# Two mixer blocks of 128 tokens finished one after the other, ahead of a stage of expert gathers

**Profiler page.** How to read it: one execution, slowest core, us unless ns; L and a number is a source line. 1 busy time by engine, 2 the same in 40 slices (tenths; PEclk the granted TensorE clock), 3 DMA queues, 4 the chain that set the end, 5 groups by cost and what they waited for, 6 DMA issues and landing times.

```text
span 1316.5 us, 14423 instructions
## 1 busy us (share of the span) xinstructions
PE 1160.9 (88%) x5102; PEld 765.6 (58%) x5102; DVE 834.3 (63%) x1802; ACT 451.1 (34%) x1004; POOL 602.8 (46%) x482
## 2 busy tenths in 40 slices
PE   4899999999999989999869789787897888977878
PEld 1688777699978789975634344343443444433333
DVE  5654876354472378665678666766677676777554
ACT  3443223656644566653132122212222122221212
POOL 0575762467787546400435344343443534444440
PEclk9896889999999999999889899898998989898899
DMA  9454133545566444330499999999999999999994
GB/s 383 172 207 169 65 128 128 176 150 186 184 239 248 162 159 144 114 144 33 195 422 421 421 422 420 422 421 421 422 421 421 422 421 421 421 421 421 422 421 191
DMA packets 53463, 381.18 MB, mean 290 GB/s; under 512 B 6032, under 2 KB 6416, under 8 KB 7568
## 3 DMA queue, kind: packets, MB, share of 16 engines
q0 software_dynamic: 36864, 268.45, 49.1%
q1 hardware_dynamic: 15392, 109.06, 22.3%
q10 hardware_dynamic: 1136, 2.76, 0.5%
HBM read 379.20 MB, written 1.05 MB: 289 GB/s over the span
## 4 chain that ended last, share of the span: by engine, by line
PE 41%; DMA 33%; DVE 7%; issue 2%; ACT 2%; POOL 1%; DVEq 0%; POOLq 0%; ACTq 0%
DMA arena<-uv_dram,arena 24%; PE bank L764 14%; PE bank L1362 10%; PE row_bank L764 6%; DMA ring<-uv_dram,arena 6%; PE bank L728 4%; DMA hT<-uv_dram,arena 2%; DMA memT<-uv_dram,arena 2%; DVE gain_rows_in L2547 2%; PE bank L1297 2%; PE row_bank L728 1%; PE bank L1132 1%; PE row_bank L1132 1%; PE bank L1338 1%; POOL arena L1869 1%
## 5 line engine op out<-in xcount | busy, mean ns | idle before, releaser
L1362 PE MATMUL bank<-arena 128*128 128x512 f32 x616 | 306.2, 651 | 71.5 <-ACT arena L1794 70.9
L1883 POOL TENSOR_TENSOR v_lo<-ring,d_hi 128x512 fp32r<-128x512 f32 x177 | 250.8, 1431 | 211.0 <-ACT d_hi L1487 115.4
L1869 POOL DMA_INDIRECT arena<-uv_dram,arena x154 | 174.2, 1131 | 307.2 <-PE bank L1362 216.8
L1362 PEld LDWEIGHTS bank<-arena 128*128 128x128 f32 x616 | 124.6, 208 | 228.6 <-issue 147.1
L1487 ACT CAST d_hi<-ring 128x512 fp32r<-128x512 f32 x188 | 114.5, 620 | 126.8 <-PE bank L764 88.4
L1362 PE MATMUL bank<-ring,arena 128*128 128x512 f32 x272 | 129.5, 624 | 24.4 <-ACT arena L1794 24.3
L1785 ACT ACTIVATE arena<-arena 128x4 f32<-128x4 f32 (+1 forms) x67 | 13.8, 205 | 374.2 <-DVE gain_rows_in L2547 372.6
L1963 DVE TENSOR_TENSOR v_lo<-ring,d_hi 128x512 fp32r<-128x512 f32 x59 | 49.8, 845 | 137.7 <-ACT d_hi L1487 129.8
L2547 DVE SCALAR_TENSOR_TENSOR gain_rows_in<-arena 128x1024 f32<-128x1024 f32 x77 | 94.3, 1225 | 66.2 <-DMA arena<-uv_dram,arena 66.2
L2547 DVE SCALAR_TENSOR_TENSOR arena<-arena 128x1024 f32<-128x1024 f32 x77 | 94.2, 1224 | 44.0 <-DMA arena<-uv_dram,arena 43.2
L1794 ACT ACTIVATE arena<-ident,arena 128x128 f32<-128x128 f32 x256 | 82.1, 390 | 112.0 <-DVE arena L2555 110.4
(11 more groups left out here) (366 smaller groups left out, 2326.4 us busy)
## 6 DMA issues: line engine op xcount, KB each, us to landing
ring<-w_dram SPq DMA_DIRECT2D x93, 1024.0 KB, 4.8
arena<-w_dram SPq DMA_DIRECT2D x5, 1024.0 KB, 5.2
ada<-w_dram SPq DMA_DIRECT2D x4, 1024.0 KB
arena<-uv_dram,arena POOLq DMA_INDIRECT x154, 24.2
ring<-uv_dram,arena POOLq DMA_INDIRECT x68
x<-x_dram SPq DMA_DIRECT2D x1, 1024.0 KB, 5.6
arena<-mem_dram ACTq DMA_DIRECT2D x1, 1024.0 KB, 11.1
arena<-const_dram ACTq DMA_DIRECT2D x1, 884.0 KB, 8.7
```

The lines of the kernel that those rows point to most:

```text
L1362: last = nc.tensor.matmul(acc[tb, c][:, :], diag[:, s % N_DIAG, :], expert_rows(s)[:, D + c * 512:D + (c + 1) * 512], start=False, stop=(s ...
L1869: nc.gpsimd.indirect_dma_start(expert_rows(s), None, uv_in, bass.IndirectOffsetOnAxis(ap=ids[:, s:s + 1], axis=0)).then_inc(s_got[s % ROWS ...
L1883: nc.gpsimd.tensor_tensor(v_lo[:, r, :], dense_quarter(d, r), d_hi[:, r, :], ALU.subtract).then_inc(s_dpl, 1)
```

**Old kernel.**

- median of 3 runs: 1321.43 us (1315.7 to 1321.44)
- the profiled execution: 1318.38 us, span 1316.5 us
- TensorE (PE) busy: 1160.9 us, 88%
- VectorE (DVE) busy: 834.3 us, 63%
- ScalarE (ACT) busy: 451.1 us, 34%
- GpSimd (POOL) busy: 602.8 us, 46%
- gathers `arena`, `ring` and others `<-uv_dram` (queue 0): 268.45 MB, 49.1% of the 16 DMA engines' span
- chain that ended last: PE 41%, DMA 33%, DVE 7%

**Computes.**

```python
o_mem = softmax(rms(q) @ rms(mem_k).T / 8) @ mem_v                 # 4 heads, 256 memory rows
z = q @ k.T / 8;  a = exp(log_sigmoid(z) + sum over later keys of log_sigmoid(-z))   # s < t
o_sb = rms(a @ v) * gain                                           # 8 heads, strictly causal
S_t = diag(f_t) S_{t-1} + (1 - f_t) i_t^T;  o_hg = rms(S_t^T silu(q_t)) * silu(g)    # 4 heads
x = x + concat(o_sb, o_hg, o_mem) @ w_out
h = rms(x) * gain
for head in range(8):                                              # PEER feed-forward
    s1, s2 = scores of h @ w_query[head] against two sets of 128 sub-keys
    16 best of s1 and of s2 -> 256 sums -> 16 best = expert numbers; gate = softmax
    y += sum over the 16 of gate * gelu(h . u[expert]) * v[expert]  # 16384 experts
x = x + y
```

**Patch.** The mixers' tail is written block by block. Block 0's values, sums (`ca0`, four heads of 128 columns in one bank), head norms and out-projection come first; block 1's (`ca1`, two heads of 256 columns) stand after it and between the first queries and keys. The Ln and the sums of both blocks are cut by columns of tokens instead of by heads. Units run in the order of `UNIT`: heads 0 and 1 of block 0, then of block 1. The buffers of the gathers lie elsewhere and open in four steps (at rows 3, 6 and 10 GpSimd waits), and the tile of sub-keys is loaded once two semaphores of the tail allow it. VectorE selects unit 1's experts ahead of block 1's residual.

```diff
+UNIT = [(0, 0), (1, 0), (0, 1), (1, 1)] + [(h, tb) for h in range(2, PEER_HEADS) for tb in range(TB)]
...
-        keep_at = P * T - 2 * SLOTW
-        keep = arena[:, keep_at:keep_at + SLOTW]
-        rows_at = keep_at - ARENA_ROWS * SLOTW
+        rows_at = P * T - (ARENA_ROWS + 2) * SLOTW
         assert where[0] <= rows_at, where[0]
-        row_slots = [arena[:, rows_at + r * SLOTW:rows_at + (r + 1) * SLOTW] for r in range(ARENA_ROWS)]
-        row_slots += [memT.rearrange("p a n -> p (a n)")] + [ring[:, r, :] for r in range(RING)]
+
+        def place(r):
+            return arena[:, rows_at + r * SLOTW:rows_at + (r + 1) * SLOTW]
+
+        keep = place(3)
+        row_slots = [place(2), place(4), memT.rearrange("p a n -> p (a n)")]
+        row_slots += [place(8), place(0), place(9)]
+        row_slots += [place(1), place(5), place(6), place(7)]
+        row_slots += [ring[:, r, :] for r in range(RING)]
...
-            wait_full(sp, ("hgx",))
-            wait_full(sp, ("ca", HEADS - 1))
+            sp.wait_ge(s_zsp, 2)
+            sp.wait_ge(s_hqe, 9)
...
+            def stick_sums_first(g):
+
+                ps = begin(("ca0", g))
+                pe.wait_ge(s_zsp, 1)
+                for j in range(4):
+                    h, at = g + 2 * j, slice(j * P, (j + 1) * P)
+                    rows, pr = stick_rows(h)
+                    open_mm(ps[:, at], con("tri"), zsp[:, h, 0:P], True)
+                    open_mm(ps[:, at], sbkT[rows, pr, 0:P], sbqT[rows, pr, 0:P])
+                    last = open_mm(ps[:, at], identb, strictb, stop=True)
+                end(last, ("ca0", g))
+
+            def stick_values_first(g):
+
+                if g == 0:
                     wait_read(pe, ("sbv", 0))
-                    wait_read(pe, ("sbv", 1))
-                if h % 4 == 0:
-                    begin(("sbo", h // 4))
-                wait_read(pe, ("ca", h))
-                ps = banks[PLAN[("sbo", h // 4)][0]]
-                at = (pr % 2) * T
-                a = aT[:, h % 2, :]
-                open_mm(ps[rows, at:at + T], sbv[:, 0, h * HD:(h + 1) * HD], a[:, 0:T], True)
-                last = open_mm(ps[rows, at + P:at + T], sbv[:, 1, h * HD:(h + 1) * HD], a[:, T:T + P], stop=True)
-                if h % 4 == 3:
-                    end(last, ("sbo", h // 4))
+                    begin(("sbo", 0))
+                wait_read(pe, ("ca0", g))
+                ps = banks[PLAN[("sbo", 0)][0]]
+                for j in range(4):
+                    h = g + 2 * j
+                    rows, pr = stick_rows(h)
+                    last = open_mm(ps[rows, pr * P:(pr + 1) * P], sbv[:, 0, h * HD:(h + 1) * HD],
+                                   aT[:, g, j * P:(j + 1) * P], True, True)
+                if g == 1:
+                    end(last, ("sbo", 0))
                 else:
                     last.then_inc(s_sbd, 1)
 
-            def hg_values():
-
-                pe.wait_ge(s_hsc, 1)
+            def stick_sums_second(j):
+
+                ps = begin(("ca1", j))
+                pe.wait_ge(s_zsp, 2)
+                for i in range(2):
+                    h, at = 4 * (j // 2) + j % 2 + 2 * i, i * T
+                    rows, pr = stick_rows(h)
+                    L = zsp[:, h, :]
+                    open_mm(ps[:, at:at + T], con("tri"), L[:, P:3 * P], True)
+                    open_mm(ps[:, at:at + P], negones, L[:, T:T + P])
+                    open_mm(ps[:, at:at + P], sbkT[rows, pr, 0:P], sbqT[rows, pr, P:T])
+                    open_mm(ps[:, at + P:at + T], sbkT[rows, pr, P:T], sbqT[rows, pr, P:T])
+                    last = open_mm(ps[:, at + P:at + T], identb, strictb, stop=True)
+                end(last, ("ca1", j))
+
+            def stick_values_second(j):
+
+                if j == 0:
+                    wait_read(pe, ("sbv", 1))
+                    begin(("sbo", 1))
+                wait_read(pe, ("ca1", j))
+                ps = banks[PLAN[("sbo", 1)][0]]
+                for i in range(2):
+                    h = 4 * (j // 2) + j % 2 + 2 * i
+                    rows, pr = stick_rows(h)
+                    at = slice(pr * P, (pr + 1) * P)
+                    for c in range(2):
+                        last = open_mm(ps[rows, at], sbv[:, c, h * HD:(h + 1) * HD],
+                                       aT[:, j % 2, i * T + c * P:i * T + (c + 1) * P], c == 0, c == 1)
+                if j == 3:
+                    end(last, ("sbo", 1))
+                else:
+                    last.then_inc(s_sbd, 1)
+
...
+                    at, col = slice(pr * P, (pr + 1) * P), slice(h * HD, (h + 1) * HD)
+                    last = open_mm(ps[rows, at], hi[:, tb, col], hacc[:, tb, h * P:(h + 1) * P], True, tb == 0)
+                    if tb == 1:
+                        last = open_mm(ps[rows, at], hi[:, 0, col], hx[:, h * P:(h + 1) * P], stop=True)
+                end(last, ("hgo", tb))
...
-                if tb == 0 and k % 2 == 0:
-                    wait_read(pe, chunks[k // 2])
+                if k in (0, 2, 4):
+                    wait_read(pe, (("memO", "hgo", "sbo")[k // 2], tb))
...
+            mem_values(0)
+            stick_sums_first(0)
+            stick_sums_first(1)
+            hg_values(0)
+            stick_values_first(0)
+            head_sums(0, 0)
+            stick_values_first(1)
             mixed_out(0, 0)
-            mixed_out(0, 1)
-            head_sums(2)
-            for k in range(2, KD):
+            head_sums(0, 1)
+            for k in range(1, KD):
                 mixed_out(0, k)
+            mem_values(1)
+            stick_sums_second(0)
+            hg_level(8)
+            normed_features(0)
+            all_queries(0)
+            hg_values(1)
+            key_scores(0)
+            stick_sums_second(1)
+            stick_values_second(0)
+            stick_sums_second(2)
+            stick_values_second(1)
+            stick_sums_second(3)
+            head_sums(1, 0)
+            stick_values_second(2)
+            stick_values_second(3)
+            head_sums(1, 1)
             mixed_out(1, 0)
             mixed_out(1, 1)
-            normed_features(0)
-            mixed_out(1, 2)
-            all_queries(0)
-            mixed_out(1, 3)
-            key_scores(0)
-            for k in range(4, KD):
+            all_queries(1)
+            key_scores(1)
+            pe.wait_ge(s_x1, 5)
+            seed(0)
+            for k in range(2, KD):
                 mixed_out(1, k)
             pe.drain().then_inc(s_o2u, 1)
+            normed_features(1)
             all_queries(2)
-            pe.wait_ge(s_x1, 5)
-            seed(0)
-            normed_features(1)
-            all_queries(1)
             key_scores(2)
-            key_scores(1)
             all_queries(3)
...
+            for cols in (slice(0, P), slice(P, 3 * P)):
+                v = zexp[:, :, cols]
                 nc.scalar.activation(v, v, ACT.Ln, bias=one).then_inc(s_zln, 1)
-            level_exp(8)
-            for tb in range(TB):
+
+            def stick_copy(tb):
+
                 ps = wait_full(act, ("sbv", tb))
                 free(nc.scalar.copy(sbv[:, tb, :], ps[:, :]), ("sbv", tb))
+
+            stick_copy(0)
...
+            mem_out(0)
+            stick_copy(1)
+            stick_weights(("ca0", 0), 0)
+            stick_weights(("ca0", 1), 1)
+            square(0, 0)
             nc.scalar.activation(stat[:, 152:153], one, ACT.Sqrt)
-            head_roots(2)
+            head_roots(0, 0)
+            square(0, 1)
+            head_roots(0, 1)
+            mem_out(1)
...
             root(0, x, 2, (0,))
             features_out4(0)
+            act.wait_ge(s_sbd, 1)
+            stick_weights(("ca1", 0), 0)
             queries_out(0)
+            wait_full(act, ("sbo", 0))
+            stick_weights(("ca1", 1), 1)
+            square(1, 0)
+            act.wait_ge(s_sbd, 2)
+            stick_weights(("ca1", 2), 0)
+            act.wait_ge(s_sbd, 3)
+            stick_weights(("ca1", 3), 1)
+            nc.scalar.activation(stat[:, 152:153], one, ACT.Sqrt)
+            head_roots(1, 0)
+            square(1, 1)
+            head_roots(1, 1)
+            queries_out(1)
             gate_exp(0)
             root(0, x, 2, (1,))
+            features_out4(1)
             queries_out(2)
-            features_out4(1)
-            queries_out(1)
             queries_out(3)
...
-                if s == ARENA_ROWS + 1:
+                if s == 3:
+                    wait_full(pool, ("ca1", 3))
+                if s == 6:
+                    wait_read(pool, ("sbo", 1))
+                if s == 10:
                     pool.wait_ge(s_o2u, 1)
...
-            strict01 = con("strict01").unsqueeze(1).to_broadcast([P, 4, P])
-            for b in range(2):
-                v = zsp[:, 4 * b:4 * b + 4, :]
-                dve.wait_ge(s_zln, HEADS + b + 1)
-                for h in range(4 * b, 4 * b + 4):
-                    wait_read(dve, ("z", h))
```

(198 more changed lines are left out.)

17 lines of the change are left out of this document (removed), and 5 rows, old and new, of the table TAIL2.

**Forecast.** The prediction took TensorE, then the DMA engines' gather stream at 421 GB/s, as the bound. A start 20 us earlier, less about 4 us given back, made 16 us off 1321.4: 1305 us, range 1297 to 1314 us.

**Effect.** The kernel now needs 0.57% less time.

The changed kernel takes 1314.86 us (median of 20 runs, 1308.7 to 1320.14), the kernel before 1321.7 us (20 runs, 1315.15 to 1331.22): ratio 0.9943, 95% interval 0.9925 to 0.9961. That is 6.8 us off where 16 were forecast. The profiled execution took 1308.7 us (span 1306.9), the fastest of the 20, so its 9.6 us against the profiled one of before (span 1316.5) flatter the change by some 3 us; the mechanism is read from it all the same.

A forecast was written before the change was run, and what follows sets the result against it.

The forecast's parts named there:

- the DMA stream bounds the rest of the kernel: Expert-row gathers: 256 gathers of 1 MB at 421 GB/s, about 2.49 us each, some 637 us; the end follows their start.
- the numbers of the first unit: First unit's selection: its expert numbers, which start the gathers, ready near 619 us instead of 639.5 us, 20 us earlier.
- block 0's out-projection: Block 0's tail: reciprocals until 591 us, projection done near 596 us, at 0.16 us for a small matmul.
- The step that failed: Block 1's residual stays near 640 us, as before the change, and the first buffer is used again near 657 us.
- the other buffers open near 630 and 634 us: Gather buffers: six rows free early, 15 us of transfers; the others open near 630 and 634 us, before those six land.
- there would be pauses: Gather stream: 15 rows begun at 621 us done at 658 us, first reuse near 657 us; pauses of 2 to 5 us likely.
- the dots stand behind unit 1's selection: After the first gathers: dots begin only after block 1's features, which stand behind unit 1's selection.
- The strongest way to the other side: Block 1's selection, sums and projection slip some 25 us, stream dry at 15 rows: about 1326 us; chance of slower 0.07.

**Why the prediction missed: the early start came, and the buffers ran out.**

The main cause of the small gain: the change starts the stream of expert rows 16.5 us earlier (first gather at 623.85 instead of 640.40 us), but the first of the 15 buffers is free again only at 673.6 us, 4 us later than before (669.6 us). The DMA engines run out of places to write and fall to 222 GB/s between 670 and 680 us; from 650 to 700 us 8.2 us of full-rate time are lost. In the profiled executions 16.5 us of earlier start and 7.0 us more from the first gather to the end (683.1 against 676.1 us) make the 9.6 us of shorter span; the medians differ by 6.8 us.

Two runs show it from both sides. With the first gather held back by 14.8 us there was no pause, and the kernel took 1319.85 us, ratio 0.9997 to the kernel before. With the first four picks (the first four expert rows of each token) dotted and added up ahead of block 1's residual, the same work in another order, the loss fell from 8.2 to 2.1 us and the kernel took 1304.43 us, ratio 0.9876.

Point by point:

- That the DMA stream bounds the rest of the kernel, at 421 GB/s or 2.49 us for a gather of 1 MB, was right. The Trainium skill, "DMA: Bandwidth & Descriptors", section "Where 436 GB/s comes from", puts the ceiling of the 16 ports at 435 GB/s; the trace's 420 to 424 GB/s agree with being near it.
- That the numbers of the first unit (the 16 expert numbers that one head picks for each token of block 0) would be ready near 619 us, 20 us earlier, was 4 us too hopeful: they were ready at 622.9 us, and other executions of the same work started the first gather 2 to 6 us later still. The mis-sized term is block 0's out-projection. The forecast gave 5 us from the last reciprocal to its end (591 to 596 us), and it took 8.4 us (592.3 to 600.7). A source call with 512 float32 columns shows in the trace as two records of 0.43 us, and the last eight calls took 7.13 us, as 16 records. At one record for each call they would have been 3.5 us, which fits the 5 us, though the forecast names no price for a call.
- The step that failed: that block 1's residual stays near 640 us, as before, and that the first buffer is used again near 657 us. The residual began at 649.7 us and the buffer was used again at 673.6 us. Of these 16.6 us, 9.7 lie ahead of the residual: 4 come from block 0; then VectorE, which had 21 us in the forecast from the first unit's numbers to the residual, took 25.3 us to the end of unit 1's selection at 648.2 us, of it 4.16 us of waiting for block 1's roots and 4.18 us for TensorE's scores of unit 1; and it waited 1.4 us more for block 1's out-projection, whose 32 records took 14.1 us. The other 6.9 us lie behind the residual: the forecast had 17 us from there to the reuse, and it took 23.9. The dots of the first four picks were done at 664.3 us, but ScalarE, which copies unit 3's queries first, came to their GELU at 669.1 us.
- That the other buffers open near 630 and 634 us was wrong too, above all for the last five: they opened at 634.6 and, behind the out-projection, at 650.8 us. Ten gathers from 623.85 us on are 24.9 us of stream, until 648.8 us, so the stream lacks 1.7 us of full rate between 650 and 660 us, before any buffer was due to be used again; with the first four picks added up early it lacked 1.9 us there too.
- That there would be pauses was the right mechanism with the wrong size: 2 to 5 us forecast, 8.2 us measured. The forecast found that 15 gathers begun at 621 us are done at 658 us, and put the reuse at 657 us, 1 us before that: its own sum had no pause in it, and the 4 us that it took off were not worked out from it. With the reuse at 673.6 us the same sum gives the starved stream.
- That the dots stand behind unit 1's selection was not what bound as built: VectorE was done with it at 648.2 us and waited for TensorE until 649.7 us. But it is only 1.5 us away from binding. With half of block 1's projection left out the kernel took 1310.74 us, ratio 0.9937, no clear difference to the 0.9943 of the whole one: in its trace the residual started right behind that selection. So the length of the projection alone did not make the buffer late.
- The strongest way to the other side, block 1's chain slipping by 25 us, is what happened in part. Its residual slipped from about 640 us (before the change: 639.4 us) to 649.7 us, and the pauses took back less than half of the early start.

**What to carry to other kernels.**

Where a ring of buffers feeds a bandwidth-bound stream, an earlier first transfer pays only as long as the buffers last until the first of them comes back: compare (first reuse minus first gather) with (buffers x time per transfer), in both kernels. Here it went from 29.2 to 49.8 us against 37.4 us, and what helped was to bring the first consumer forward, with no new buffer. Look at the later reuses too: moving 5 us of other work from ahead of the first group to ahead of the second only moved the pause (1315.3 us against 1314.86). When matmuls are priced from a trace, count its records and not the calls in the source, since float32 calls of 512 columns showed as two.

**What the runs showed of the hardware.**

TensorE paid for waiting. In the changed kernel it was idle from 650.5 to 655.3 us behind block 1's residual, and from 655 to 660 us its granted clock was 0.51, the 1.2 GHz level; unit 2's 32 query matmuls took 4.83 us, the same number of unit 1's, at a granted clock of 1.00 (2.4 GHz), 3.73 us. The Trainium skill, "TensorE: Matmul & The Clock Gate", Part 1, names these two levels and ties them to how busy TensorE has been; by that rule, the trace agrees. It is 1.1 us of the way to the first reuse.

Work moved out of the way of one deadline can miss the next: with unit 3's queries moved behind the first four values the first reuse came 3 us sooner and the second group 2.3 us later (61.9 instead of 59.6 us after the first gather), and the time didn't fall.
